# Memory keys and values inside the pipeline, and the samples' short convolution on GpSimd

### What does this kernel compute?

```python
def hybrid_layer(x, conv_prev, qkv_prev, s0, mem_k, mem_v, w_in, ...):
    proj = jnp.einsum("bld,de->ble", x, w_in)
    glu_a, glu_b, conv_gate, qkv, dn_gate, beta_in, decay_in, mem_q, mem_gate = jnp.split(proj, splits, axis=-1)
    # convolution group
    hc, conv_state = causal_dwconv(glu_a * sigmoid(glu_b), conv_prev, conv_w)          # width 31
    out_conv = silu(layer_norm(hc + conv_b, ...)) * silu(conv_gate)
    # delta group: 8 heads of 128
    qkv_c, qkv_state = causal_dwconv(qkv, qkv_prev, qkv_conv_w)                        # width 4
    q, k, v = jnp.split(silu(qkv_c), 3, axis=-1)
    o, s_final = gated_delta_rule(l2_normalize(q), l2_normalize(k), v, g, beta, s0)    # chunks of 64
    out_dn = rms_norm(o) * silu(dn_gate)
    # memory group: 4 heads of 128, 256 memory tokens
    p = softmax(einsum("blhd,bmhd->bhlm", mem_q, mem_k) * 128 ** -0.5)
    out_mem = einsum("bhlm,bmhd->blhd", p, mem_v) * silu(mem_gate)
    y = layer_norm(DEEPNORM_ALPHA * x + concat([out_conv, out_dn, out_mem]) @ w_out, ln_g, ln_b)
    return y, conv_state, qkv_state, s_final
# prompt: mem_k = mem_prompt @ w_mem_k, mem_v = mem_prompt @ w_mem_v, both are outputs too
# samples: mem_k, mem_v and s0 come from caches
```

### What does the change do?

- The keys and values of the four memory heads become an 18th set of projection chunks (n = 17) in period 15 of the pipeline, in alternating chunks of 256 columns (keys, features on partitions) and 2 x 128 columns (values, tokens on partitions). The memory rows mt are loaded at period 13. ScalarE copies each chunk to one of two staging tiles, VectorE casts it to bf16, and a store writes it out in the new layout of omk and omv.
- The ring of weights has all keys and values before all queries and gates.
- The second block has six slots per head in place of eight, two steps of the layer norm in a slot in place of one, starts the samples' walk at slot 25 in place of 33 and the output at 27 in place of 35. The last output weights go where the convolution's rows were, loaded from slot 17; the rows of the residual come in halves into one tile in place of two.
- GpSimd multiplies and adds the four taps of the samples' q, k and v into a tile of its own; ScalarE's SiLU of it comes three slots later than before.

```diff
-    for h in range(4):
-        for x in range(4):
-            RING[x].append(("M", h, x))
+    for x0 in (0, 2):
+        for h in range(4):
+            for x in (0, 1):
+                RING[(2 * h + x) % 4].append(("M", h, x0 + x))
...
+    CHUNKS.append([(17, x, 0) for x in range(8)])
...
     # SyncE, pipeline
+                        for c in range(8):
+                            e.wait_ge(s_tap, CI[17, c, 0] + 1)
+                            out = omv[c // 2].rearrange("m c d -> m (c d)") if c % 2 else omk[c // 2]
+                            e.dma_start(out=out, in_=kvst[c % 2]).then_inc(s_kvo[c % 2], 16)
...
     # TensorE, pipeline
+                            if c[0] == 17:
+                                if c[1] == 0 and k0 == 0:
+                                    e.wait_ge(s_mT, 16)
+                                for k in range(k0, k1 + 1):
+                                    if c[1] % 2 == 0:
+                                        ins = e.matmul(out=psb[ci % 2][:, 0:256], lhsT=wt(w)[:, k, :], rhs=mT[:, k, :], start=k == 0, stop=k == 15)
+                                        continue
+                                    for q in (2 * k, 2 * k + 1):
+                                        mc, kk = q // 16, q % 16
+                                        ins = e.matmul(out=psb[ci % 2][:, 128 * mc:128 * mc + 128], lhsT=mT[:, kk, 128 * mc:128 * mc + 128], rhs=wt(w)[:, kk, :], start=kk == 0, stop=kk == 15)
...
     # VectorE, pipeline
-                            if c in OWNS and qs[0] == 0:
-                                sv = av[:, 342:470].rearrange("p (s l) -> p s l", l=8)
-                                o.inc(e.tensor_scalar(out=sv, in0=pres[:, :, 3:11], scalar1=pv[:, PV_QW + 4 * fc + 3:PV_QW + 4 * fc + 4], scalar2=None, op0=ALU.mult))
-                                for q in range(3):
-                                    o.wait()
-                                    o.inc(e.scalar_tensor_tensor(out=sv, in0=pres[:, :, q:q + 8], scalar=pv[:, PV_QW + 4 * fc + q:PV_QW + 4 * fc + q + 1], in1=sv, op0=ALU.mult, op1=ALU.add))
...
     # GpSimd, pipeline (ahead of the taps of the long convolution and of the powers)
+                        if b == 13 and j == 0:
+                            e.wait_ge(s_ctap, 4)
+                            e.wait_ge(s_un, 16 * 4)
+                            e.dma_start(out=mT, in_=mt_d[:, :, :]).then_inc(s_mT, 16)
...
+                        for c in P_END.get(prev(b, j, 2), []):
+                            if c not in OWNS:
+                                continue
+                            m, fc = OWNS[c], 8 * kind_of(c) + c[0] % 8
+                            e.wait_ge(s_pre, m)
+                            if m > 1:
+                                e.wait_ge(s_silS, m - 1)
+                            cw = [pv[:, PV_QW + 4 * fc + q:PV_QW + 4 * fc + q + 1] for q in range(4)]
+                            o.inc(e.tensor_scalar(out=accS[:], in0=pres[:, :, 3:11], scalar1=cw[3], scalar2=None, op0=ALU.mult))
+                            for q in range(3):
+                                o.wait()
+                                o.inc(e.tensor_scalar(out=tapS[:], in0=pres[:, :, q:q + 8], scalar1=cw[q], scalar2=None, op0=ALU.mult))
+                                o.wait()
+                                ins = e.tensor_tensor(out=accS[:], in0=accS[:], in1=tapS[:], op=ALU.add)
+                                if q == 2:
+                                    ins.then_inc(s_cvS, 1)
+                                else:
+                                    o.inc(ins)
...
     # second block
-            W0, OUT0 = 33, 35
-            OB = [0, 1, 5]
-            ITEMS = ["mk", "mkv", ("mq", 0), ("mg", 0), ("mq", 1), ("mg", 1), ("mq", 2), ("mg", 2)]
+            W0, OUT0 = 25, 27
+            OB = [0, 1, 0, 1] + [5, 0, 1] * 11
             def item(g):
-                return (g // 8, ITEMS[g % 8]) if g < 32 else (None, None)
+                return (("mq", "mg")[g % 6 // 3], g // 6, g % 3) if 0 <= g < 24 else None
...
             def ln(g):
-                return (g // 8, g % 8 // 4, g % 4) if 0 <= g < 24 else (None, None, None)
+                return [(2 * g + i, g // 4, g % 4 // 2, 2 * (g % 2) + i) for i in range(2)] if 0 <= g < 12 else []
...
     # GpSimd, second block
-                    e.dma_start(out=mT[:], in_=mt_d[:, :, :]).then_inc(s_mx3, 16)
...
+                        key = item(g - 1)
+                        if key and key[2] == 2:
+                            w = ("M", key[1], 2 if key[0] == "mq" else 3)
+                            load_next(e, w)
...
-                        if g == 3:
+                        if g == 1:
                             for k4 in range(2):
                                 e.dma_start(out=wo[k4], in_=w_out[k4]).then_inc(s_wo[k4], 16)
-                        if g == 26 or g == 32:
-                            e.wait_ge(s_pj, PJ["mkv", 3] if g == 26 else PJ["mg", 3, 2])
-                            for i in (0, 1) if g == 26 else (2, 3):
-                                e.dma_start(out=wo[2][:, i:i + 1, :], in_=w_out[2][:, i:i + 1, :]).then_inc(s_wo[2], 16)
-                            if g == 32:
-                                e.dma_start(out=wo[3], in_=w_out[3]).then_inc(s_wo[3], 16)
+                        if g == 17:
+                            e.wait_ge(s_mx1, 12)
+                            e.dma_start(out=wo[3], in_=w_out[3]).then_inc(s_wo[3], 16)
```

More of the change, by code:

```diff
@@ L137, in build_nc @@
         CHUNKS.append([(n, x, j) for x in range(2 if n < 8 else 4) for j in range(3)])
-    for n in range(17):
+    CHUNKS.append([(17, x, 0) for x in range(8)])
+    for n in range(18):
         for (_, x, j) in CHUNKS[n]:
-            count_pj((n, x, j), None, ("P", n, x))
+            count_pj((n, x, j), None, ("P", n, x) if n < 17 else ("M", x // 2, x % 2))
     for c in range(4):
@@ L146, in build_nc @@
     for h in range(4):
-        count_pj(("mk", h), "a", ("M", h, 0))
-        count_pj(("mkv", h), "a", ("M", h, 0), ("M", h, 1))
         for j in range(3):
             count_pj(("mq", h, j), "a", ("M", h, 2))
+        for j in range(3):
             count_pj(("mg", h, j), "d", ("M", h, 3))
@@ L250, in build_nc @@
         aq = [sb(dl, [128, 8, 128], BF)]
+        ubm = sb(dl, [128, 1056])
+        ubuf = ubm[:, 0:1054]
+        KTp = [ubm[:, 128 * h:128 * h + 128].bitcast(BF) for h in range(4)]
+        Vp = [ubm[:, 512 + 128 * h:640 + 128 * h].bitcast(BF).rearrange("p (c n) -> p c n", n=128) for h in range(4)]
         dl2 = ExitStack()
@@ L267, in build_nc @@
         vT = [sb(dl2, [128, 1024], BF) for _ in range(2)]
-        acc = [sb(dl2, [128, 470]) for _ in range(2)]
+        accs = sb(dl2, [128, 940])
+        acc = [accs[:, 470 * i:470 * i + 470] for i in range(2)]
+        kvst = [accs[:, 256 * i:256 * i + 256] for i in range(2)]
+        mT = region[:, 12 * NM:12 * NM + 4096].rearrange("p (k n) -> p k n", n=256)
+        s_mT, s_kvd = sem("s_mT"), sem("s_kvd")
+        s_kvo = [sem("s_kvo%d" % i) for i in range(2)]
         pres = sb(dl2, [128, 16, 11])
+        accS, tapS = sb(dl2, [128, 16, 8]), sb(dl2, [128, 16, 8])
+        s_cvS, s_silS = sem("s_pcvS"), sem("s_psilS")
         hist = [sb(dl2, [128, 3, 48]) for _ in range(2)]
@@ L380, in build_nc @@
         P_MM, P_END = {}, {}
-        for n in range(17):
-            m = 16 * len(CHUNKS[n]) // 24
+        for n in range(18):
+            m = 16 * len(CHUNKS[n])
             for j in range(24):
                 todo = []
-                for q in range(m * j, m * j + m):
+                for q in range(m * j // 24, m * (j + 1) // 24):
                     if not todo or todo[-1][0] != CHUNKS[n][q // 16]:
@@ L404, in sil @@
         def sil(c):
-            return CONVN[c] + sum(1 for d in OWNS if CONVN[d] <= CONVN[c])
+            return CONVN[c]
         SQR = {}
@@ L524, in _ @@
                 for h in (6, 7):
+                    if h == 7:
+                        for c in range(8):
+                            e.wait_ge(s_tap, CI[17, c, 0] + 1)
+                            out = omv[c // 2].rearrange("m c d -> m (c d)") if c % 2 else omk[c // 2]
+                            e.dma_start(out=out, in_=kvst[c % 2]).then_inc(s_kvo[c % 2], 16)
                     e.wait_ge(s_sf, bt_no(8 + h, 7))
                     e.dma_start(out=odelta_p[h], in_=Sf[:, h, :]).then_inc(s_odp, 16)
+                for i in range(2):
+                    e.wait_ge(s_kvo[i], 16 * 4)
                 for i in range(2):
@@ L618, in _ @@
                                         e.wait_ge(s_cv, CONVN[f])
-                            m, c0, w = chunk_cols(c)
-                            for k in range(k0, k1 + 1):
-                                ins = e.matmul(out=psb[ci % 2][:, 0:w], lhsT=wt(("P", c[0], c[1]))[:, k, :], rhs=m[:, k, c0:c0 + w], start=k == 0, stop=k == 15)
+                            if c[0] == 17:
[9 more added lines that the diff above has]
```

(123 more changed lines are left out.)

245 lines of the change are left out of this document (110 added, 135 removed).

### Where does the old version spend its time?

One profiled execution on the slowest core, in us unless ns is written; L12 is line 12 of the kernel. 1 busy time (PEld: TensorE's weight loads), 2 busy tenths in 40 slices (PEclk: granted clock), 3 DMA queues, 4 the chain that ended last, 5 costly groups with the idle time before them and its releaser, 6 DMA issues. The chain is left out here.

```text
span 1464.7 us, 32972 instructions; the slowest of 8 cores (1449.0 to 1464.7 us)
## 1 busy us (share of the span) xinstructions
PE 1093.6 (75%) x11388; PEld 654.8 (45%) x11388; DVE 868.8 (59%) x1603; ACT 580.6 (40%) x1244; POOL 629.4 (43%) x684
## 2 busy tenths in 40 slices
PE   1687966977967988687888887897374766389994
PEld 0355544544544555444455554554243434244441
DVE  0344488688688587878666676655303234247775
ACT  0345543434434454334444444443323444223332
POOL 2122278578578345464324233243121211326653
PEclk9788997987979999898999999998587888689997
DMA  9942130320311241121212212121097436866762
GB/s 145 161 74 50 24 53 7 53 40 16 54 30 21 48 65 35 30 36 30 50 35 40 43 30 48 33 47 32 3 163 139 87 65 123 151 232 209 244 225 90
DMA packets 53154, 112.18 MB, mean 77 GB/s; under 512 B 20848, under 2 KB 34544, under 8 KB 49008
## 3 DMA queue, kind: packets, MB, share of 16 engines
q0 software_dynamic: 21648, 66.79, 28.1%
q1 hardware_dynamic: 31344, 43.27, 9.7%
HBM read 156.38 MB, written 21.07 MB: 121 GB/s over the span
## 5 line engine op out<-in xcount | busy, mean ns | idle before, releaser
L621 PE MATMUL ps<-t 128*128 128x345 bf16 (+3 forms) x2496 | 497.8, 343 | 90.0 <-DVE t L1047 51.0
L621 PEld LDWEIGHTS ps<-t 128*128 128x128 bf16 x2496 | 233.2, 103 | 237.0 <-issue 102.0
L1047 DVE SCALAR_TENSOR_TENSOR t<-ps,t 128x342 f32<-128x342 f32 (+1 forms) x360 | 204.8, 569 | 80.3 <-ACT t L823 63.2
L1082 DVE SCALAR_TENSOR_TENSOR t<-t 128x1024 f32<-128x1024 f32 x120 | 163.9, 1366 | 4.7
L1538 PE MATMUL ps<-t 128*128 128x512 bf16 x576 | 133.3, 386 | 0.7 <-DMA t<-w_out 0.7
L831 ACT CAST t<-t 128x128 bf16<-128x128 f32 x128 | 38.1, 298 | 229.1 <-DVE t L974 228.7
L209 POOL DMA_DIRECT2D t<-w_blk x76 | 46.0, 606 | 188.2 <-PE ps L621 166.7
L1199 POOL TENSOR_TENSOR t<-t 128x342 bf16<-128x342 bf16 (+1 forms) x72 | 57.8, 802 | 143.3 <-ACT t L847 127.0
L1219 POOL TENSOR_SCALAR t<-t 128x128 f32<-128x128 f32 x120 | 105.2, 876 | 12.8 <-POOL t L1221 11.1
L828 ACT ACTIVATE t<-ps,t 128x128 bf16<-128x128 f32 x128 | 46.9, 367 | 159.1 <-PE ps L597 159.1
L823 ACT ACTIVATE t<-ps,t 128x342 f32<-128x342 f32 (+1 forms) x120 | 65.8, 549 | 73.1 <-PE ps L621 73.0
(11 more groups left out here) (253 smaller groups left out, 2081.4 us busy)
## 6 DMA issues: line engine op xcount, KB each, us to landing
t<-w_blk POOLq DMA_DIRECT2D x76, 512.0 KB, 5.7
t<-xres SPq DMA_DIRECT2D x9, 1024.0 KB, 8.8
y<-t SPq DMA_DIRECT2D x9, 1024.0 KB, 4.3
t<-sdelta SPq DMA_DIRECT2D x16, 512.0 KB, 5.6
odelta_s<-t SPq DMA_DIRECT2D x16, 512.0 KB, 6.0
t<-w_out POOLq DMA_DIRECT2D x3, 2048.0 KB, 29.5
t<-xo POOLq DMA_DIRECT2D x2, 2364.0 KB, 66.2
t<-ck POOLq DMA_DIRECT2D x4, 1024.0 KB, 8.5
```

What stands on the lines that cost most here:

```text
L621: ins = e.matmul(out=psb[ci % 2][:, 0:w], lhsT=wt(("P", c[0], c[1]))[:, k, :], rhs=m[:, k, c0:c0 + w], start=k == 0, stop=k == 15)
L1047: ins = e.scalar_tensor_tensor(out=av[:, 0:w], in0=bk[:, q:q + w], scalar=pv[:, PV_QW + 4 * fc + q:PV_QW + 4 * fc + q + 1], in1=av[:, 0:w] ...
L1082: o.inc(e.scalar_tensor_tensor(out=hv, in0=src, scalar=cw, in1=hv, op0=ALU.mult, op1=ALU.add))
```

### What were the times without the change?

| | before |
|---|---|
| median of three runs | 1465.97 us |
| the profiled execution's own time | 1466.33 us |
| its span on the slowest core (cores 1449.0 to 1464.7) | 1464.7 us |
| TensorE busy | 1093.6 us (75%) |
| VectorE busy | 868.8 us (59%) |
| ScalarE busy | 580.6 us (40%) |
| GpSimd busy | 629.4 us (43%) |
| HBM read, written | 156.38 MB, 21.07 MB |

### What was predicted before the run?

It took TensorE to bound the pipeline and transfers as much as TensorE the stage after. Tail about 78 us less (70 and 14 won, 6 lost), middle even, output unchanged: 1466 - 78, rounded to 1,390 us, range 1,368 to 1,425.

### Did it help?

The edit hardly moved the run time (-0.47%).

The changed kernel takes 1457.55 us, the median of 20 runs, against 1464.55 us for the kernel before in the same session: a ratio of 0.9953, 95% interval 0.9935 to 0.9971. It is faster by 0.5% where 5% were forecast.

What follows compares the result with a forecast made beforehand.

Steps and rivals of the forecast that it cites:

- I count the middle as even: Pipeline before its last period: recovering part of 51.0 us convolution idle time offsets VectorE's new wait for GpSimd; no net change.
- the 70 us that the waits on transfers were to give: After the pipeline: the first two transfer waits vanish, about half of the other 43.6 us stays; about 70 us less.
- way to slower: Pipeline: GpSimd's bursts are not hidden and hold it full length; 131 us lost against 78 won, about 1,519 us; slower 0.05.
- That VectorE's taps held TensorE up: Pipeline: 51.0 us of TensorE idle time put down to VectorE's convolution; moving the samples' taps should recover part.
- The sum counted 78 us for it and the last period together: Tail: shorter transfer waits and departing key matmuls, less the lengthened last period; about 78 us less.
- 14 of key matmuls: After the pipeline: the key matmuls leave, 4 x 3.57 us or 14 us.
- four transfers in the chain of waits, 91.3 us: After the pipeline: memory rows 10.96, values' store 36.77, weight block 14.02, output weights 29.55 us.
- The waits for the memory rows and for the store of the values: After the pipeline: the first two waits, 10.96 and 36.77 us, should vanish.
- about half was left in the sum: After the pipeline: of 43.6 us about half stays, as remaining weights, caches and output weights must pass in shorter time.
- the 6 us that the sum allowed for it: Last pipeline period: keys and values fill gaps where TensorE waits for the state recurrence, lengthening it by an estimated 6 us.
- The output stage kept its pace: Output stage: it should itself keep its pace; no change counted.

### Why was the prediction wrong?

The forecast was 1,390 us, and the kernel took 1457.55 us. The direction was right; the step that failed is "I count the middle as even", the middle being the pipeline ahead of its last period. A second one was mis-sized: the 70 us that the waits on transfers were to give.

**The middle.** The prediction named the mechanism: GpSimd's burst of four multiplies and three adds for the samples' taps stands directly ahead of the power that the output normalisation waits for, so that VectorE would wait for it. It priced the bursts at 131 us in all, but used this only for its way to slower; in the sum it set the loss equal to the gain from taking the taps off VectorE, without a price for either net of what is hidden. Both can be priced. Putting the taps back on VectorE alone took the changed kernel from 1457.55 to 1410.9 us, so the middle was not even but cost 46.7 us; the GpSimd part alone, added to the kernel before, cost 45.9 us. This is the main cause of the measured outcome: without it the time, 1410.9 us, would have lain in the forecast range of 1,368 to 1,425 us. Within the pipeline the two sides come apart by period. In periods 6 and 7 there are bursts but no output normalisation yet, and the changed kernel is 7.8 us shorter than with the taps on VectorE (125.76 against 133.57 us). In periods 8 to 13, with the normalisation, it is 56.3 us longer (435.98 against 379.68 us), for 18 bursts 3.1 us each.

**Place, not amount.** Moving the burst behind the power, with all of GpSimd's work kept, took the changed kernel from 1457.55 to 1380.83 us. The trace shows why the place matters so much. All engines walk their programs in order: the power, 0.72 us long, waits for a burst of 4.7 us; VectorE's scaling waits for the power; TensorE's two transposes wait for the scaling, and the recurrence and the projections stand behind them. In the trace TensorE's idle time ahead of those transposes rose from 30.0 us in the kernel before to 90.0 us. The wait costs a second time behind it: in one occurrence TensorE's granted clock fell from 1.00 to 0.50 while it stood for 5.11 us, and eight projections took 2.51 us in place of 1.34. Of the 76.7 us that the move gave, all in periods 8 to 13, 50.3 us were idle time and 26.4 us the same work done faster, at a mean granted clock of 0.98 in place of 0.89. The prediction had no term for the clock.

The strongest way to slower that the prediction gave, each burst holding the pipeline for its whole 5.5 us, was this mechanism with a size of 131 us. Measured were 76.7 us against the same bursts behind the power, or 56.3 us against the taps on VectorE. Only 18 of the 24 bursts stand ahead of a power at all; in periods 6 and 7 the place of the burst made no difference (125.76 against 125.27 us). And a burst does not delay the power by its whole length: in the trace one took 4.7 us and had begun 0.7 us before the power's input was written, with 4.0 us left of it.

**What leaving VectorE is worth.** With the burst in the way this showed only in periods 6 and 7 and in TensorE's wait for the convolution, not in the time. With the burst behind the power the kernel is 30.1 us faster than with the taps on VectorE (1380.83 against 1410.9 us), and that wait falls from 45.4 to 19.3 us. That VectorE's taps held TensorE up was right.

The Trainium skill, "Perfetto Trace Analysis", section "Optimizing Scalar/DVE Operations", says that work can be offloaded when VectorE is saturated, but that an offload to GpSimd "might not help", for the shared SBUF port. That reason does not account for the result here: the same offload lost 46.7 us at one place in GpSimd's program and won 30.1 us at another, with the same instructions on both engines.

**The second block.** The sum counted 78 us for it and the last period together; without the GpSimd part the rest of the change brought 1464.4 - 1410.9 = 53.5 us. In the traces the stretch from the last pipeline matmul to the output projection fell by 58.2 us (231.0 to 172.8 us) where 84 us were counted, 70 of waits on transfers and 14 of key matmuls. TensorE's busy time in it fell by 27.1 us (134.9 to 107.9 us); the value matmuls left too, and the sum had no price for them. Its idle time fell by 31.1 us (96.0 to 65.0 us), and this is where the 70 us fail: the sum took the lengths of four transfers in the chain of waits, 91.3 us, for time in which the stage stands. TensorE was idle for 50.2 us of them: 11.0 us beside the memory rows, 13.3 of the 36.8 us of the store of the values, 4.1 of the 14.0 us of a weight block and 21.9 of the 29.6 us of the output weights. For the last two it hardly waited. Most of its idle time beside the output weights, 17.7 us, is put down to ScalarE's cast of the samples' state (L1567), which itself waited 15.2 us for the transfer of that state. The DMA engines were busy throughout this stretch (share 1.00), so what the output weights cost by way of that transfer stays open. From the waits of TensorE in the kernel before (1,071 to 1,290 us):

```profile
PE ps L1437 <- ACT t L1567: 17.7, 1, 17.7
...
PE ps L1538 <- DMA t<-w_out: 0.7, 1, 0.7
...
PE ps L227 <- DMA t<-w_blk: 0.3, 1, 0.3
```

The waits for the memory rows and for the store of the values vanished as forecast. Of the other two transfers, the weight block and the output weights, 43.6 us together, about half was left in the sum; the chain of the kernel after has one transfer of 25.27 us, in which TensorE stood for 9.9 us. That its length comes near the half is luck: it is another load, the samples' cached keys, which the prediction named only among what still has to pass. That load stood in GpSimd's program behind a wait of 15.55 us for the convolution group's layer norm and beside 2 MB of output weights; moving those weights three slots later made the changed kernel 11.5 us faster (1446.04 us). A transfer of output weights, 27.42 us, is then the long one in the chain. The DMA engines were busy for 0.99 or more of the time from 1,217 to 1,273 us in the kernel after, so the bytes themselves may bound this stretch; no run shows it.

New idle time came in as well. Each slot now carries up to two steps of the layer norm, and the waits of TensorE in the kernel after (1,100 to 1,285 us) put 14.8 us to ScalarE's mean of the layer norm, where the kernel before had 1.1 us; GpSimd's part of it has 6.2 us, as before (6.3):

```profile
PE ps L1547 <- ACT t L1678: 14.8, 3, 6.8
PE ps L1537 <- DMA t<-ck: 9.9, 1, 9.9
...
PE ps L1547 <- POOL t L1932: 6.2, 3, 4.0
```

No run separated these, so that part is read from the trace and not shown by a run.

**What was right.** The keys and values fill gaps of the last period: TensorE is busy for 35.1 us of it in place of 25.5, and it takes 50.8 us in place of 49.7, less than the 6 us that the sum allowed for it, an estimate without a working. The granted clock in that period is 0.91 in place of 0.56, which the forecast did not count on. The output stage kept its pace, 181.1 us to the end against 179.1.

### What carries over to other kernels?

When work moves to an engine with idle time, ask first what stands behind it in that engine's program, and who waits for that: a tiny instruction behind a burst of 4.7 us held up VectorE and TensorE, and the same burst one place later in the same slot turned a loss of 46.7 us into a gain of 30.1. Busy shares don't show this (GpSimd had 50% and 53%); the idle time ahead of the instruction that waits does. In the same way the length of a transfer in a chain of waits is not what its removal gives: of 29.6 us of output weights TensorE waited directly for 0.7 us. A mechanism that is named in a forecast has to be priced there, from the time between its input and its consumer, or given a chance that widens the range.

### What did the runs show of the hardware?

GpSimd's multiply and add on 128 x 128 elements are not of one length: the page gives 896 and 659 ns on average for those of the long convolution, the burst read from the timeline of the kernel after has 0.60 and 0.45 us, and the whole burst took 4.7 us where 5.5 were counted from the averages of the kernel before.

TensorE's work got longer behind its waits. In periods 8 to 13 it was busy for 325.2 us in the kernel after and for 298.8 us with the burst moved behind the power, for the same matmuls, at mean granted clocks of 0.89 and 0.98.

VectorE's scaling of the output, a product of two tiles in SBUF (L1157), takes 0.43 us as a median in the kernel after, but 1.40 us where a GpSimd instruction on SBUF begins 0.02 us ahead of it, at 743.15 us:

```profile
743.13 2.43 POOL L1235 TENSOR_TENSOR t<-t 64x512 bf16<-64x512 bf16 x2
```

The Trainium skill, "SBUF — State Buffer", section "SBUF: two separate sides", says that a VectorE instruction with two SBUF inputs and a GpSimd instruction that reads SBUF exclude each other for the length of the first. This occurrence roughly agrees: the two GpSimd instructions have 2.43 us together, so about 1.2 us each, and VectorE's ends 0.2 us after the first of them would. All 13 of the 32 that took 0.84 us or more in the kernel after begin 0.02 to 0.20 us behind a GpSimd product or sum of two tiles. Beside a GpSimd multiply with one input tile the trace differs from the page: with the burst moved, the scaling at 749.57 us began 0.17 us into a multiply of 0.61 us and took 0.47 us. The mean of the 32 (751 ns) against the median puts about 10 us of VectorE's time to such waits in the whole run, an estimate; no run isolated it.
